# A hybrid encoder layer: row tables of the decays loaded one step earlier, and the place of ScalarE's decay and norm exponentials

**Profiler page.** How to read it: one execution, slowest core, us unless ns; L and a number is a source line. 1 busy time by engine, 2 the same in 40 slices (tenths; PEclk the granted TensorE clock), 3 DMA queues, 4 the chain that set the end, 5 groups by cost and what they waited for, 6 DMA issues and landing times. The chain is left out here.

```text
span 2866.9 us, 94978 instructions; the slowest of 8 cores (2811.9 to 2866.9 us)
## 1 busy us (share of the span) xinstructions
PE 2523.1 (88%) x34974; PEld 1695.5 (59%) x34974; DVE 1644.6 (57%) x2708; ACT 1728.7 (60%) x4086; POOL 1104.0 (39%) x1098
## 2 busy tenths in 40 slices
PE   5897999999998788888888888898987898897998
PEld 2453444654443566676777676677766677674544
DVE  4796777337775245555556555556655566563454
ACT  4685888333443666676677665677766777672222
POOL 6788554040000334443444444345444444430000
PEclk9999999999999889999999999999999999998999
DMA  7654344351134422322323232323322223227983
GB/s 213 185 162 100 80 85 78 87 177 65 67 94 105 86 41 56 80 56 58 84 55 91 48 57 56 50 61 64 63 57 61 58 54 63 57 67 221 296 268 131
DMA packets 319198, 275.27 MB, mean 96 GB/s; under 512 B 162816, under 2 KB 282640, under 8 KB 318496
## 3 DMA queue, kind: packets, MB, share of 16 engines
q1 hardware_dynamic: 304752, 216.12, 32.5%
q0 software_dynamic: 14000, 53.07, 5.6%
HBM read 189.02 MB, written 80.08 MB: 94 GB/s over the span
## 5 line engine op out<-in xcount | busy, mean ns | idle before, releaser
L1615 ACT ACTIVATE sb_pT<-ps 128x384 bf16<-128x384 f32 (+1 forms) x2752 | 1098.5, 509 | 357.8 <-PE ps L1585 355.0
L1585 PE MATMUL ps<-sb_qt,sb_arena 128*128 128x384 bf16 (+1 forms) x2752 | 917.8, 334 | 199.8 <-ACT sb_pT L1615 176.7
L1602 PE MATMUL ps<-sb_arena,sb_pT 128*128 128x129 bf16 x8192 | 935.2, 224 | 15.2 <-issue 14.4
L1602 PEld LDWEIGHTS ps<-sb_arena,sb_pT 128*128 128x128 bf16 x8192 | 707.4, 100 | 212.8 <-issue 46.3
L1585 PEld LDWEIGHTS ps<-sb_qt,sb_arena 128*128 128x128 bf16 x2752 | 273.7, 99 | 225.7 <-issue 204.1
L1447 POOL TENSOR_TENSOR sb_tE<-sb_GR,sb_GC 128x256 f32<-128x256 f32 x64 | 41.1, 643 | 825.0 <-DMA sb_GR<-gr_s 825.0
L1286 DVE TENSOR_TENSOR sb_NI<-ps,sb_msk 128x256 f32<-128x256 f32 x192 | 81.5, 424 | 455.4 <-PE ps L1146 454.3
L784 PE MATMUL ps<-sb_hT,sb_wbf 128*128 128x512 bf16 x1024 | 237.5, 379 | 1.9 <-DVE sb_fst L941 1.9
L716 PE MATMUL ps<-sb_hT,sb_wbf 128*128 128x512 bf16 x768 | 185.7, 386 | 16.5 <-PEq L104 11.6
L1146 PE MATMUL ps<-sb_W 64*64 64x64 f32 x7168 | 176.7, 238 | 6.1 <-issue 6.0
L1287 DVE COPY sb_W<-ps 128x768 f32<-128x768 f32 x192 | 181.8, 947 | 0.0
(11 more groups left out here) (227 smaller groups left out, 4367.6 us busy)
## 6 DMA issues: line engine op xcount, KB each, us to landing
sb_xt<-x SPq DMA_DIRECT2D x64, 512.0 KB, 5.3
sb_arena<-w_in POOLq DMA_DIRECT2D x10, 2048.0 KB, 11.6
szT_s<-sb_fst SPq DMA_DIRECT2D x128, 128.0 KB, 1.8
sb_BQ<-qk_s SPq DMA_DIRECT2D x128, 128.0 KB, 4.7
sb_GR<-gr_s SPq DMA_DIRECT2D x128, 128.0 KB, 4.9
sb_KV<-kv_s SPq DMA_DIRECT2D x128, 128.0 KB, 3.0
sb_EG<-eg_s SPq DMA_DIRECT2D x128, 128.0 KB, 4.7
sb_sz<-szT_s SPq DMA_DIRECT2D x32, 512.0 KB, 8.7
```

Source lines behind the costliest of these rows:

```text
L1585: pe.matmul(ps[:, hh % 4, 0:w * 128], kT[g][:, n * 128:(n + 1) * 128], qt[b % 2][:, 0:w * 128], start=True, stop=True).then_inc(a_s, 1)
L1602: i = pe.matmul(acc(a), pT[hh % NP][:, hs(a)], vp[g][:, kt, 0:129], start=(kt == 0 and a == 0), stop=(kt == NT - 1 and a == w - 1))
L1615: act.activation(out=pT[hh % NP][:, 0:w], in_=ps[:, hh % 4, 0:w], func=AF.Exp, scale=SCALE).then_inc(a_p, 1)
```

**Timings so far.**

| | before |
|---|---|
| median of 3 executions | 2930.59 us (2848.18 to 3061.24) |
| profiled execution, its own time | 2868.47 us |
| its span, slowest core (core 1) | 2866.9 us |
| spans of the cores | 2811.9 to 2866.9 us |
| PE busy | 2523.1 us (88%) |
| ACT busy | 1728.7 us (60%) |
| DVE busy | 1644.6 us (57%) |
| POOL busy | 1104.0 us (39%) |
| mean granted TensorE clock | 0.951 of full speed on core 1 |

**Reference program.**

```python
D_MODEL, BATCH, SEQ, CHUNK, HEAD_DIM = 1024, 8, 4096, 64, 128

# per layer: x + RMSNorm_post(W_out([A | B | M] * silu(z)))
def axial_gqa_attention(q, k, v):            # A: 8 query heads, 2 key/value heads
    ...
        sc = jnp.einsum('bkgqd,bksd->bkgqs', qblk, kt).astype(jnp.float32)
        p = jax.nn.softmax(sc, axis=-1).astype(vt.dtype)
        return jnp.einsum('bkgqs,bksd->bkgqd', p, vt)

def gated_delta_rule_chunked(q, k, v, g, beta):   # B: 4 heads, 2 directions
    ...
    g = jnp.cumsum(g.reshape(*lead, n, CHUNK), axis=-1)
    decay = jnp.exp(jnp.where(incl, g[..., :, None] - g[..., None, :], -jnp.inf))
    k_beta = k * beta[..., None]
    lower = jnp.where(strict, jnp.einsum('...id,...jd->...ij', k_beta, k) * decay, 0.0)
    ...
    sol = lax.linalg.triangular_solve(t_mat, rhs, left_side=True, lower=True, unit_diagonal=True)
    intra = jnp.einsum('...id,...jd->...ij', q, k) * decay
    ...
    def step(state, inp):
        qc, kc, uc, wc, ac, dc = inp
        v_new = uc - jnp.einsum('...cd,...de->...ce', wc, state)
        o = jnp.einsum('...cd,...de->...ce', qc, state) + jnp.einsum('...ij,...je->...ie', ac, v_new)
        state = state * dc[..., None, None] + jnp.einsum('...cd,...ce->...de', kc, v_new)
        return state, o
```

**Modification.**

`GR` of step s+3 is requested at unit "b3" of step s, where `GR` of step s+2 was requested at unit "z2" of step s; the first loop is preceded by one more load. There is still one buffer, and the load still waits until POOL has read the table before it. ACT's decay exponentials move from unit "z2" to "b3", which is one unit earlier, and the norm's Ln and Exp from "b3" to "b2". All of ACT's units are done four attention half steps behind their place in the table, where it was two. The number of transfers, matmuls and exponentials is the same.

```diff
             load_kv(1)
             load_gr(1)
+            load_gr(2)
             for s in range(-1, NCH + 2):
                 for u in UNITS:
                     if s >= 0:
@@ SyncE
                         if u == "z4" and s + 2 < NCH:
                             load_bq(s + 2)
-                        if u == "z2" and s + 2 < NCH:
-                            load_gr(s + 2)
+                        if u == "b3" and s + 3 < NCH:
+                            load_gr(s + 3)
                         if u == "z3" and s + 2 < NCH:
                             load_kv(s + 2)
@@ ScalarE, units of the delta rule
                     if s == -1 and u == "b1":
                         decay(0)
-                    if u == "z2" and s < NCH - 2:
+                    if u == "b3" and s < NCH - 2:
                         decay(s + 2)
-                    if u == "b3" and s - 2 >= H:
+                    if u == "b2" and s - 2 >= H:
                         norm_rs(s - 2)
@@ ScalarE, half steps
                 act.activation(out=pT[hh % NP][:, 0:w], in_=ps[:, hh % 4, 0:w], func=AF.Exp, scale=SCALE).then_inc(a_p, 1)
-                for k in range(due[hh - 2]):
+                for k in range(due[hh - 4]):
                     next(delta, None)
```

**Effect.** Change in run time: -6.7%.

| | before | after |
|---|---|---|
| median | 2898.17 us (4 executions, 2848.18 to 3061.24) | 2676.07 us (4 executions, 2648.94 to 2889.93) |
| ratio, 95% interval | | 0.9335 (0.9188 to 0.9482) |
| span of the profiled execution, slowest core | 2866.9 us (core 1) | 2673.7 us (core 6) |
| PE busy | 2523.1 us (88%) | 2468.4 us (92%) |
| mean granted clock of that core | 0.951 | 0.979 |

Two of the four executions of the kernel before and one of the four after ran disturbed and lie well above the others; the ratio leaves them out.

What follows compares the result with a forecast made beforehand. PE was taken to set the main stage's pace, idling partly through a late row table via POOL and ACT. Removing 145 us of waits and 35 us of clock loss gave 2930.6 - 180 = 2750 us, range 2665 to 2860.

Steps and rivals of the forecast that it cites:

- A whole step, some 23 us, earlier: Main stage: the change sends the row table some 23 us earlier, so it lands well before POOL wants it.
- The waits: Main stage: of PE's 163 us waiting for ACT, 145 us counted as removed, as 39 of 44 stalls have this cause.
- The clock: Main stage: about 110 us lost to a granted clock averaging 0.93; a third, 35 us, counted as regained.
- The pauses: PE's stalls inside bursts, taken to give back half of the gain at the upper part of the range.
- The 62 us: The profiled execution was 62 us below the median of before, which set the lower part of the range.
- Asking one unit earlier: Main stage: ACT asks for its input one unit earlier, said to cost little against the 23 us.
- the feared wait for DVE: ACT's decay at b3 meets DVE still multiplying the previous step's tables, waiting some 2 us in each of 62 steps.
- The rival built on it, 2990 us: Main stage: ACT's waits for DVE plus late norm units outweigh 2.5 us gained per step; about 2990 us, slower 0.03.
- the late norm: Part of the 2990 us case: the norm's units on ACT come late as well; no separate size given.
- Four half steps behind, ACT would idle anyway: Behind a burst ACT has emptied all score banks, so its 0.8 us of exponentials fall where it would idle.

**Why the prediction was right, and where its terms were off.**

**The cause was named rightly.** The prediction said that a late row table makes POOL, then ACT, then PE wait, and that asking for it a step earlier takes this away. The main cause of the measured gain is the earlier request. With only SyncE's request for the row table moved up, and ScalarE's exponentials left where they were, the kernel took 0.9408 (0.9338 to 0.9478) of the time before; with all of the change it took 0.9335 (0.9188 to 0.9482). With only ScalarE's exponentials moved, and the request as late as before, it took 1.0229 (1.0172 to 1.0285). PE's wait for ACT in the main stage went from 176.7 us to 9.6 us with the whole change, and ACT's wait for POOL from 169.6 us to 5.6 us.

**Why the table was late.** SyncE sends its transfers in program order, and its waits for the attention hold it until the next block begins. Its longest waits in the main stage of the kernel before are these (us in total, times, longest; L1547 is the wait in `load_q`):

```profile
SPq L1547 <- PE ps L1585: 740.9, 72, 18.8
SPq L1109 <- DVE sb_yb L1375: 260.4, 31, 14.4
SPq L1551 <- DVE sb_yq L1641: 117.6, 73, 3.5
```

L1551 is the wait for the last block's attention output, L1109 the wait for the norm's output of an earlier delta step. L1547 and L1551 are both passed at the start of a block, and 58 of the 62 requests for the row table from the third step on came out behind one of these two. A request that stands behind that point in the program goes out only when the block begins, however long its buffer has been free. In the step shown of before, POOL had waited 22.07 us for the table, the request went out at 1728.17 us, and POOL could start at 1733.44 us. Moving the request up by one unit within the same step already cut PE's wait for ACT from 176.7 us to 68.5 us and the time to 0.9633 of before.

**"A whole step, some 23 us, earlier" was too much.** There is one buffer, so the request still waits until POOL has read the table before it. Over 60 steps of the slowest core, the request went out 19.1 us after POOL had begun to read the previous table in the kernel before, and 2.9 us after it in the kernel after (medians): 16 us earlier, not 23. POOL then reads the new table 19.3 us after its request, where it was 6.4 us. That was enough: outside the first steps POOL no longer waits for it.

**The sum, term by term.** The forecast took the terms from the slowest core. The last column has the mean of the eight cores.

| term | forecast | measured, slowest core | measured, mean |
|---|---|---|---|
| PE's waits for ACT | -145 us | -167.1 us (176.7 to 9.6) | -157.0 us (166.4 to 9.4) |
| other idle time of PE | not in the sum | +36.6 us (60.6 to 97.2) | +13.8 us (55.9 to 69.7) |
| PE busy for the same matmuls | -35 us | -53.9 us (1434.0 to 1380.1) | -65.8 us (1433.7 to 1367.9) |
| main stage | -180 us | -184.4 us (1671.3 to 1486.9) | -209.0 us (1655.9 to 1447.0) |

That the total on the slowest core came so close is luck: two terms that were too small, by 22 and 19 us, were offset by 37 us of a third.

- The waits: the prediction took 39 of 44 stalls, 145 us, from a window that left out the start of the stage. Nearly all of them went: between 1000 us and the end of the stage 163.4 us became 2.5 us.
- The clock: it took 35 us, a third of a loss of 110 us, and gave no working for the third. On the slowest core 54 us came back. The length of PE's waits for ACT and the clock of the stage went together: 220 us of waits at 0.92 (only ScalarE's part), 177 us at 0.94 (before), 69 us at 0.96 (the request one unit earlier), 10 us at 0.98 (only SyncE's part, and the whole change). At 10 us of waits the busy time still differed by 11 us between the last two (1391.5 and 1380.1), so the waits are not all of it.
- The pauses: PE's stalls inside bursts, the runs of small matmuls of the delta rule, were the reason for the upper end of the range, but had no term in the sum. Idle time that the profile puts down to "issue" was 51 us before and 85 us after on core 6, now the slowest, and 45 us and 42 us on core 1, the slowest before. By core, PE's idle time outside its waits for ACT was 46 to 67 us before (mean 56) and 55 to 97 us after (mean 70). What these pauses are was not tested.

**The start of the sum was the largest error.** The forecast of 2750 us took the 180 us from the median of 2930.59 us, which rested on three executions between 2848 and 3061 us. The profiled execution had 2868 us, and seven later ones a median of 2861 us. Taken from there, the same sum gives 2681 us, where 2676 us was measured. As it stood, the forecast was 74 us too high, and the measured time lies 11 us above the lower end of the range. The 62 us named as the reason for that end lead to 2688 us, not to 2665 us; the rest had no working.

**Asking one unit earlier cost nothing that shows.** That also held: in the step shown, POOL's result lay ready 10 us before ACT's exponential, and the feared wait for DVE, with a single `EI`, came to 1.0 us in the whole stage. The rival built on it, 2990 us, did not add up either: 2 us in each of 62 steps are 124 us, less than the 2.5 us per step that it set against them, and the late norm had no price.

**"Four half steps behind, ACT would idle anyway" carried no weight that shows.** With all of the change but two half steps behind in place of four, the kernel took 0.9333 (0.928 to 0.9387) of the time before, and PE waited 2.8 us for ACT outside the first steps. Where the table is late, the place of ACT's exponentials matters, as the 1.0229 shows. Whether the units' move from "z2" to "b3" and from "b3" to "b2" gives the 0.7% between 0.9408 and 0.9333 stays open, as the intervals overlap.

**How the clock loss looks.** After PE had stood for 3.86 us, its matmuls of the next burst ran slower. The first two lines are from that burst, and the last two from the next burst of small matmuls of the same kernel, with the same counts and shapes, 7 us later (start, us, engine, line).

```profile
1738.53 1.13 PE L1146 MATMUL ps<-sb_W 64*64 64x64 f32 x32
1739.44 0.65 PE L1146 MATMUL ps<-sb_W,sb_NI 64*64 64x64 f32 x16
...
1745.52 0.69 PE L1146 MATMUL ps<-sb_MT 64*64 64x64 f32 x32
1746.03 0.41 PE L1146 MATMUL ps<-sb_W 64*64 64x64 f32 x16
```

32 matmuls took 1.13 us and then 0.69 us, 16 took 0.65 us and then 0.41 us. The granted clock between 1738 and 1743 us was 0.66, the mean of a part at 1.2 GHz and a part at 2.4 GHz. The Trainium skill gives these two states in "TensorE: Matmul & The Clock Gate", Part 1, the lower one for an array that has been idle. The trace agrees: the slow matmuls follow the wait, and the fast ones the work. So such a wait of PE is paid twice, once while it stands and again in the matmuls behind it. On the slowest core 54 us of busy time went together with 167 us of waits.

**What to carry to other kernels.**

Where an engine that is mostly idle (POOL, 39% busy) waits for a transfer, look at what comes behind it in other engines' streams before calling the wait harmless: here it reached PE by way of ACT. Here the transfer's start was set by its place in the issuing engine's program, behind waits that had nothing to do with it. So look there first, and move the request up before anything is moved at the consumer. And start a sum from the executions that agree with each other, not from a median of three that spread over 7%.

**What the runs showed that was not expected.**

PE stops in the middle of a burst, between matmuls of one product, with nothing that the profile shows to wait for. The first fence is of the kernel before, the second of the kernel after.

```profile
1718.50 0.28 PE L1146 MATMUL ps<-sb_X,sb_NI 64*64 64x64 f32 x3
1722.10 0.70 PE L1146 MATMUL ps<-sb_X,sb_NI 64*64 64x64 f32 x13 [3.33 <-issue]
```

```profile
1615.25 0.28 PE L1147 MATMUL ps<-sb_X,sb_NI 64*64 64x64 f32 x3
1617.69 0.45 PE L1147 MATMUL ps<-sb_X,sb_NI 64*64 64x64 f32 x13 [2.16 <-issue]
```

It is the same place in the program, behind the third matmul of the product: the pause stands before the 18,378th of the core's 34,974 matmuls in both traces. Another place that recurs is the 15,642nd, before which core 1 paused for 1.4 us in the kernel before and core 6 for 3.5 us in the kernel after. After the pause of 3.33 us the granted clock fell to 0.67 (1724 to 1730 us) and 13 matmuls took 0.70 us. After the pause of 2.16 us it stayed at 1.00 (1605 to 1625 us), and the same 13 took 0.45 us. With PE's waits for ACT gone, idle time without a visible wait is the largest that is left in the stage: 85 of the 107 us for which PE is idle on the slowest core, between matmuls of one product and elsewhere. Its cause stays open.
